# A two-layer retention and convolution decoder on eight cores: one PSUM bank for the retention's outputs, a fourth rotating bank, and more weights converted by GpSimd's DMA queue

## The diff under test

- Transposed queries and keys go to the rotating banks instead of bank 3. The outputs of the retention use bank 5 alone. In the retention's loop bank 7 is a fourth rotating bank.
- Five weight blocks of the convolution layer (`ug` 2 to 5 and the second `fm` block) are converted by the GpSimd DMA instead of being staged. There are 12 such blocks instead of 7, issued at 6 steps of the retention loop of group 1 (3 before), in two gate tiles and four sum steps of section (1,0).
- Row loads of the next section's norm are issued one step earlier; in the convolution loop their squares run ahead of a gate tile.
- The square of the mean comes from ScalarE instead of VectorE. The mean square of the output norm, and its power of -0.5 on GpSimd, are made right after the output projection instead of in the residual steps.

```diff
--- before.py
+++ after.py
@@ -251,8 +251,8 @@
             e.ret_keys(r + 1)
         if 4 <= s < 12:
             e.mem_scores(0, k, s - 4)
-        if after is not None and 9 <= s < 13:
-            e.norm_load(after[0], after[1], s - 9)
+        if after is not None and 8 <= s < 12:
+            e.norm_load(after[0], after[1], s - 8)
         if before is not None and s < 4:
             if s == 1:
                 e.residual_load(before[0], before[1], 3)
@@ -359,8 +359,10 @@
             e.mem_scores(1, k, 2 * cb + 1)
         if cb >= 2:
             e.ln_sum(k, cb - 2)
-        if after is not None and 5 <= cb < 9:
-            e.norm_load(after[0], after[1], cb - 5)
+        if after is not None and 4 <= cb < 8:
+            e.norm_load(after[0], after[1], cb - 4)
+        if after is not None and 6 <= cb < 10:
+            e.norm_square(after[0], after[1], cb - 6)
         if cb < 8:
             e.gate_in(k, 4 + cb)
         else:
@@ -372,11 +374,10 @@
             e.glu_store(k, 4 + cb)
         if 1 <= cb < 5:
             e.mem_turn(1, k, cb - 1)
-        if after is not None and 6 <= cb < 10:
-            e.norm_square(after[0], after[1], cb - 6)
-            e.norm_row(after[0], after[1], cb - 6)
         if cb >= 4:
             gate(1)
+        if after is not None and 6 <= cb < 10:
+            e.norm_row(after[0], after[1], cb - 6)
         if after is not None and after[0] == 0 and cb in (8, 9):
             e.rope_angle(after[1], cb - 8)
         if after is not None and after[0] == 0 and cb == 11:
@@ -662,7 +663,7 @@
             src = w_src(w)
             if src in s_cast or src in [w_src(x) for x in staged]:
                 continue
-            if src[:2] == ("out", 1) or src[:2] == ("fm", 1) and src[2] > 1:
+            if src[:2] == ("out", 1) or src[:2] == ("fm", 1) and src[2] > 0 or src[0] == "ug" and src[1] > 1:
                 s_cast[src] = sem("cast_" + "_".join(str(x) for x in src))
             else:
                 staged.append(w)
@@ -813,6 +814,7 @@
                 filled = [0] * 8
                 freed = [0] * 8
                 turn = [0]
+                in_loop = [False]
 
                 def fill(key, b):
                     if b in owed:
@@ -822,9 +824,10 @@
                     filled[b] += 1
                     N.banks[key] = (b, filled[b], b, freed[b])
 
-                def tile_bank(n=3):
+                def tile_bank():
+
                     turn[0] += 1
-                    return turn[0] % n
+                    return (0, 1, 2, 7)[turn[0] % (4 if in_loop[0] else 3)]
 
                 def mm(out, pairs):
                     ins = None
@@ -982,10 +985,12 @@
                     def ret_keys(self, r):
                         k, hp, c = r // 16, r % 16 // 4, r % 4
                         t.wait_ge(s_qk, N.at("qk", (k, hp, c)))
-                        fill(("rk", r), 3)
-                        turned(3, QK[hp % 2][:, c, :], 4).then_inc(s_full[3], 1)
+                        b = tile_bank()
+                        fill(("rk", r), b)
+                        turned(b, QK[hp % 2][:, c, :], 4).then_inc(s_full[b], 1)
 
                     def ret_scores(self, r):
+                        in_loop[0] = r % 16 < 15
                         t.wait_ge(*empty(("rk", r)))
                         fill(("sc", r), 4)
                         q = qkT[r % 2]
@@ -1002,15 +1007,15 @@
                         t.wait_ge(*empty(("v", k, hp, c)))
                         if not first:
                             t.wait_ge(s_stbf, N.at("stbf", r - 1 if c else r - 13))
-                        fill(("o", r), 5 + r % 2 * 2)
+                        fill(("o", r), 5)
                         for h in range(2):
-                            o = bank(5 + r % 2 * 2)[:, h * DV:(h + 1) * DV]
+                            o = bank(5)[:, h * DV:(h + 1) * DV]
                             ins = t.matmul(o, lhsT=ST[r % 2][:, h, :], rhs=v[:, c, h * DV:(h + 1) * DV],
                                            start=True, stop=first)
                             if not first:
                                 ins = t.matmul(o, lhsT=q[:, h, :], rhs=state_bf[:, 2 * hp + h, :],
                                                start=False, stop=True)
-                        ins.then_inc(s_full[5 + r % 2 * 2], 1)
+                        ins.then_inc(s_full[5], 1)
                         fill(("d", r), 6)
                         for h in range(2):
                             ins = t.matmul(bank(6)[:, h * DV:(h + 1) * DV],
@@ -1161,9 +1166,6 @@
 
                     def ln_stats(self, k):
                         v.wait_ge(*empty(("lm", k)))
-                        v.tensor_tensor(out=VAR[:], in0=MEAN[:], in1=MEAN[:], op=ALU.mult).then_inc(s_ln, 1)
-                        N.up("ln", (k, 0))
-                        v.wait_ge(s_ln, N.at("ln", (k, 0)))
                         v.wait_ge(*full(("lq", k)))
                         v.scalar_tensor_tensor(out=RSTD[:], in0=bank(6), scalar=1.0 / BW, in1=VAR[:],
                                                op0=ALU.mult, op1=ALU.subtract).then_inc(s_free[6], 1)
@@ -1232,7 +1234,7 @@
                     def ret_out(self, r):
                         k, hp, c = r // 16, r % 16 // 4, r % 4
                         first = k % ngs == 0 and c == 0
-                        o2 = bank(5 + r % 2 * 2)[:, 0:2 * DV].rearrange("p (h v) -> p h v", h=2)
+                        o2 = bank(5)[:, 0:2 * DV].rearrange("p (h v) -> p h v", h=2)
                         d2 = bank(6)[:, 0:2 * DV].rearrange("p (h v) -> p h v", h=2)
                         v.wait_ge(*full(("o", r)))
                         for h in range(2):
@@ -1274,17 +1276,17 @@
                             v.tensor_tensor(out=otmp[c][:, 512 * nb:512 * nb + 512], in0=bank(4 + c),
                                             in1=gpost[:, L, 512 * nb:512 * nb + 512], op=ALU.mult
                                             ).then_inc(s_free[4 + c], 1)
+                            if nb == 1:
+                                v.tensor_tensor(out=o_rs[c], in0=o_ss[c][:, 0:1], in1=o_ss[c][:, 1:2], op=ALU.add
+                                                ).then_inc(s_on, 1)
+                                N.up("on", (L, k, c))
+                                v.wait_ge(s_on, N.at("on", (L, k, c)))
+                                v.tensor_scalar(out=o_rs[c], in0=o_rs[c], scalar1=1.0 / D, scalar2=EPS,
+                                                op0=ALU.mult, op1=ALU.add).then_inc(s_ms, 1)
+                                N.up("ms", ("op", L, k, c))
 
                     def residual(self, L, k, c):
                         i = xnum["r", L, k, c]
-                        v.wait_ge(s_sq, N.at("sq", ("op", L, k, 1, c)))
-                        v.tensor_tensor(out=o_rs[c], in0=o_ss[c][:, 0:1], in1=o_ss[c][:, 1:2], op=ALU.add
-                                        ).then_inc(s_on, 1)
-                        N.up("on", (L, k, c))
-                        v.wait_ge(s_on, N.at("on", (L, k, c)))
-                        v.tensor_scalar(out=o_rs[c], in0=o_rs[c], scalar1=1.0 / D, scalar2=EPS,
-                                        op0=ALU.mult, op1=ALU.add).then_inc(s_ms, 1)
-                        N.up("ms", ("op", L, k, c))
                         v.wait_ge(s_xl[i % 3], 16 * (i // 3 + 1))
                         v.wait_ge(*empty(("op", L, k, 1, c)))
                         v.wait_ge(s_rstd, N.at("rstd", ("op", L, k, c)))
@@ -1419,7 +1421,8 @@
 
                     def ln_stats(self, k):
                         a.wait_ge(*full(("lm", k)))
-                        a.activation(out=MEAN[:], in_=bank(5), func=AF.Copy, scale=1.0 / BW).then_inc(s_free[5], 1)
+                        a.activation(out=MEAN[:], in_=bank(5), func=AF.Copy, scale=1.0 / BW)
+                        a.activation(out=VAR[:], in_=bank(5), func=AF.Square, scale=1.0 / BW).then_inc(s_free[5], 1)
 
                     def ln_std(self, k):
                         a.wait_ge(*empty(("lq", k)))
@@ -1453,9 +1456,9 @@
                         if r >= 2:
                             a.wait_ge(*full(("tn", r - 2)))
                         for h in range(2):
-                            ins = a.activation(out=ON[r % 2][:, h * DV:(h + 1) * DV], in_=bank(5 + r % 2 * 2)[:, h * DV:(h + 1) * DV],
+                            ins = a.activation(out=ON[r % 2][:, h * DV:(h + 1) * DV], in_=bank(5)[:, h * DV:(h + 1) * DV],
                                                func=AF.Identity, scale=r_rs[r % 2][:, h:h + 1], bias=r_nb[r % 2][:, h:h + 1])
-                        ins.then_inc(s_free[5 + r % 2 * 2], 1)
+                        ins.then_inc(s_free[5], 1)
 
                     def mem_exp(self, L, k, i):
                         c, p = i // 2, i % 2
@@ -1487,8 +1490,9 @@
                         a.wait_ge(*full(("rk", r)))
                         if r >= 2:
                             a.wait_ge(*full(("o", r - 2)))
```

(21 more changed lines are left out.)

## The program it belongs to

```python
D_MODEL, BATCH, SEQ, MEM_LEN = 1024, 16, 2048, 256     # 8 retention heads of 128 (q, k) and 192 (v), chunks of 128
for i in range(2):                       # layer 0: retention; layer 1: causal depthwise convolution of width 31
    h = rmsnorm(x, norm_pre_g[i])
    if i == 0:
        q, k, v, xq, gate = split(h @ ret_w_in)        # widths 1024, 1024, 1536, 512, 2048
        branch = per_head_norm(chunkwise_retention(rotary(q), rotary(k) * 128 ** -0.5, v))
        # per chunk: scores = q k^T * decay; o = scores v + (q state) * xi; state = state * decay + (k * zeta)^T v
    else:
        u, g, xq, gate = split(h @ conv_w_in)          # widths 1536, 1536, 512, 2048
        branch = silu(layernorm(causal_conv31(u * sigmoid(g)) + dw_b))
    xa = softmax(xq mem_k^T * 128 ** -0.5) mem_v       # 4 heads over 256 memory rows
    y = concat(branch, xa) * silu(gate)
    x = x + rmsnorm(y @ w_out[i], norm_post_g[i])
```

## Baseline

| | |
|---|---|
| median of 3 runs | 2797.1 us (2796.61 to 2809.66) |
| the profiled execution, its own time | 2821.36 us |
| its span on the slowest core (core 5) | 2819.5 us; the cores span 2769.4 to 2819.5 us |
| busy on core 5: TensorE (PE) | 2369.3 us, 84% |
| ScalarE (ACT), VectorE (DVE), GpSimd (POOL) | 46%, 43%, 17% |
| mean granted TensorE clock, core 5 | 0.944 |
| moved by DMA | 526.11 MB, mean 187 GB/s |

### Its profile

The page is one execution under the profiler, slowest core; times in us unless marked ns, Lnnn a source line. Parts: engine busy times, 40 slices in busy tenths (PEclk is TensorE's granted clock), DMA queues, the critical chain, the costliest instruction groups (busy, mean ns, idle before and its releaser), DMA issues.

```text
span 2819.5 us, 49448 instructions; the slowest of 8 cores (2769.4 to 2819.5 us)
## 1 busy us (share of the span) xinstructions
PE 2369.3 (84%) x14864; PEld 1136.1 (40%) x14864; DVE 1222.9 (43%) x2970; ACT 1294.0 (46%) x2665; POOL 469.7 (17%) x846
## 2 busy tenths in 40 slices
PE   2778777668988998989988898989988998988885
PEld 1344343223443445434443345434453444433332
DVE  3254252305553267335553257235563257333424
ACT  3465362424463447344463447344463446444342
POOL 2343131111220014001220014001130013100000
PEclk9899899889999999999999999999999999999898
DMA  7985868985448644665447644664537744665653
GB/s 229 264 271 165 228 158 247 241 199 169 152 139 237 199 152 162 203 188 189 143 137 239 195 146 164 193 194 165 180 122 236 212 136 150 206 197 166 214 169 107
DMA packets 205518, 526.11 MB, mean 187 GB/s; under 512 B 24272, under 2 KB 121680, under 8 KB 179408
## 3 DMA queue, kind: packets, MB, share of 16 engines
q1 hardware_dynamic: 195936, 514.73, 58.5%
q0 software_dynamic: 7600, 7.41, 1.9%
q10 hardware_dynamic: 1728, 0.83, 0.1%
HBM read 453.55 MB, written 84.08 MB: 191 GB/s over the span
## 4 chain that ended last, share of the span: by engine, by line
PE 41%; DMA 21%; issue 9%; DVE 9%; ACT 8%; SPq 8%; POOL 3%; ACTq 1%; DVEq 0%; POOLq 0%
PE psum L832 23%; PE psum L1042 12%; DMA glu_s<-stage 12%; SPq L1792 4%; PE psum L838 2%; DMA X<-x 2%; PE psum L935 2%; DMA convT<-conv_w_in 2%; DMA convT<-ret_w_in 1%; DVE G L1139 1%; DVE convT L1173 1%; DMA convT<-ret_w_out 1%; DVE convT L1180 1%; ACT qkT L1490 1%; ACT ON L1456 1%
## 5 line engine op out<-in xcount | busy, mean ns | idle before, releaser
L832 PE MATMUL psum<-hT,WS 128*128 128x512 bf16 x4128 | 1013.2, 396 | 113.1 <-ACT yT L1389 44.0
L832 PEld LDWEIGHTS psum<-hT,WS 128*128 128x128 bf16 x4128 | 398.2, 101 | 633.9 <-issue 243.1
L1042 PE MATMUL psum<-WS,yT 128*128 128x512 bf16 x2048 | 455.3, 383 | 22.7 <-DVE yT L1187 15.8
L832 PE MATMUL psum<-WS,hT 128*128 128x384 bf16 (+1 forms) x2080 | 438.9, 364 | 38.2 <-ACT V L1366 22.8
L1525 POOL TENSOR_TENSOR small<-small,mhalf 128x1 f32<-128x1 f32 x132 | 77.4, 586 | 1412.6 <-DVE small L1285 939.6
L1042 PEld LDWEIGHTS psum<-WS,yT 128*128 128x128 bf16 x2048 | 201.0, 99 | 270.9 <-issue 37.9
L832 PEld LDWEIGHTS psum<-WS,hT 128*128 128x128 bf16 x2080 | 200.9, 100 | 227.7 <-issue 67.8
L1274 DVE TENSOR_TENSOR convT<-psum,gpost 128x512 f32<-128x512 f32 x128 | 88.5, 691 | 442.6 <-ACT junk L1305 441.8
L1548 POOL TENSOR_TENSOR QK<-G 128x512 bf16<-128x512 f32 x128 | 170.5, 1337 | 444.3 <-DVE G L1139 443.3
L1389 ACT ACTIVATE yT<-psum 128x512 bf16<-128x512 f32 x256 | 151.1, 597 | 159.7 <-PE psum L832 159.4
L1150 DVE SCALAR_TENSOR_TENSOR stage<-z,psum 128x512 bf16<-128x512 f32 x96 | 66.0, 687 | 352.7 <-ACT z L1398 352.7
(11 more groups left out here) (97 smaller groups left out, 2751.5 us busy)
## 6 DMA issues: line engine op xcount, KB each, us to landing
WS<-wo_s SPq DMA_DIRECT2D x60, 1024.0 KB, 6.3
WS<-wfm_s SPq DMA_DIRECT2D x52, 1024.0 KB, 7.5
G<-glu_s SPq DMA_DIRECT2D x384, 135.0 KB, 3.8
WS<-wug_s SPq DMA_DIRECT2D x42, 1024.0 KB, 6.1
X<-x SPq DMA_DIRECT2D x64, 512.0 KB, 7.5
X<-xm_s SPq DMA_DIRECT2D x64, 512.0 KB, 6.6
WS<-wqk_s SPq DMA_DIRECT2D x28, 1024.0 KB, 6.0
CW<-cw_s SPq DMA_DIRECT2D x96, 256.0 KB, 4.7
```

The source lines that it names most:

```text
L832: ins = t.matmul(out, lhsT=l, rhs=r, start=(i == 0), stop=(i == len(pairs) - 1))
L1042: ins = t.matmul(bank(b), lhsT=yT[:, OUT_ROWS[8 * h + i], h_cols(c)], rhs=w_tile(w)[:, i, :], start=(h == 0 and i == 0), stop=(h == 1 and ...
```

## Expected

The prediction took staging to set the pace in section (1,0), with TensorE waiting for GpSimd's conversions. Its terms, 15 - 1 + 5 = 19 us gained, gave 2778 us, range 2745 to 2808.

## Measured

The edit saved 1.0% of the run time.

The changed kernel takes 2774.16 us (median of 4 runs, 2766.76 to 2779.27) against 2799.82 us before: 25.7 us less, a ratio of 0.990 with a 95% interval of 0.9865 to 0.9936. Its profiled execution took 2771.66 us. That of the kernel before took 2821.36 us, some 20 us over its median, so the two profiles stand further apart than the times.

What follows compares the result with a forecast made beforehand.

Steps and rivals of the forecast that it cites:

- 15 us from the conversions: Section (1,0): five blocks leave staging; 17.3 us of waits plus 3 us idle, less 5 us for delayed loads, 15 us gained.
- 1 us lost by the banks: Retention loops: 6 us charged for outputs waiting on the normalisation, 5 us credited for freed banks, 1 us lost.
- 5 us from the small changes off TensorE's path: Earlier row loads, output norm and square of the mean shorten chains off TensorE, 5 us gained as an estimate.
- 17.3 us of waits for staged conversions: Section (1,0): TensorE's direct waits for GpSimd's conversions, 17.3 us, credited as gained.
- 3 us of idle time: Section (1,0): 3 us of the idle 18.9 us in the 50 us from 510 credited as gained.
- added traffic would cost only 5 us: Loop of group 1: loads delayed by the added traffic take back 5 us.
- the wait for the turned keys only moves to the scores: Retention loops: transposed keys leave bank 3, but scores need their copy directly after the output's transposes, so the wait moves.
- outputs wait 0.1 to 0.2 us a step for the normalisation: Retention loops: the single output bank makes each output wait for the previous normalisation, 0.1 to 0.2 us a step.
- the rival in which the single bank closes a loop longer than a step: Retention loops: output-normalisation-output loop costs 0.3 us in each of 120 steps, 36 us, making 2813 us; slower had chance 0.15.

## Afterwards

### Why the prediction was right on the time and wrong on its parts

The forecast was 2778 us, a gain of 19 us, made of 15 us from the conversions, 1 us lost by the banks and 5 us from the small changes off TensorE's path. Measured were 2774.16 us, a gain of 25.7 us. Direction and size are right, the size by luck: the conversions cost time instead of gaining 15 us, and one of the small changes alone gained more than twice the 5 us set down for all of them.

**The main cause is the output norm's statistics.** The sum, the scaling and the power of -0.5 of each row's mean square now follow the output projection instead of standing in the residual steps. Alone, on the kernel before, this gave a ratio of 0.9944 (0.9903 to 0.9985), some 16 us on the slowest core and 11.6 us in the mean of all cores. With it taken back from the whole change, the ratio was 0.9968 (0.9936 to 0.9999) where the whole had 0.990. The seven later convolution loops show where: 701.7 us before, 685.9 us with this alone, 680.6 us in the changed kernel, 702.9 us in it with the statistics back. The failed step of the prediction is its term of 5 us for chains "off TensorE". The chain isn't off it. At the start of each convolution loop TensorE's second score matmul waits for ScalarE's exponentials, these stand behind the copy of the convolution's first block, and that copy waits for the residual, which waited 0.81 us for GpSimd's power. Without the wait for the power, TensorE waits 3.37 us in place of 4.05 us.

**That 0.7 us is worth more than itself because of the clock.** TensorE idles for 3.4 to 4 us there, and then its granted clock can fall to the lower of its two levels, 1.2 GHz. The traces of all ten kernels agree on this, over 56 loop starts each (seven loops on eight cores). In the six kernels with the statistics in the residual steps the wait was 4.03 or 4.04 us in the mean, and the lower level came in the first 25 us of 55 or 56 of the 56 loops. In the four with the statistics moved it was 3.40 us, and the lower level came in 34 to 39 of the 56. The time at that level was 6.1 us a loop before and 3.9 us with the statistics alone moved; in the changed kernel it was 4.6 us, and 8.8 us in it with the statistics back. Four microseconds less at half speed give back about 2 us of work, by division. By the steps of the loop, the first two are 2.0 us shorter with the statistics moved within the changed kernel, 14 of its 22.3 us in seven loops. Another 7 us are at the step that starts a new block of feature weights, where TensorE waited 20.9 us in all in place of 25.6 us in the mean of the cores; why this wait shrank was not isolated. The Trainium skill's page "TensorE: Matmul & The Clock Gate" (Part 1, the HAM clock gate) says that the clock is set by how busy the engine has been recently and has two levels. The traces agree: the level fell during this wait or shortly after it, and no record of the ten kernels has another share than 0.5 or 1.0.

**The conversions cost time.** The step that failed: 17.3 us of waits for staged conversions and 3 us of idle time would go, and added traffic would cost only 5 us. With the conversions alone the kernel was slower, ratio 1.0056 (1.003 to 1.0081), and 16.4 us slower in the mean of all cores. In the stages, the convolution loop of section (1,0) became 19.8 us shorter, but the retention loop ahead of it 7.0 us and the stretch between them 17.5 us longer. The cost of the traffic was the term mis-sized: DMA engines were busy 0.97 of that retention loop in the changed kernel against 0.72 before, GpSimd's conversion of a block still staged waited 39.5 us at once for its float32 weights, and one wait of TensorE of 20.5 us for GpSimd's conversion stands in place of 17.3 us in two. With the five blocks staged again within the changed kernel the ratio was 0.9847 (0.9796 to 0.9897), so the change would probably be faster without this part. There it costs 3 us in the mean of all cores' spans, perhaps across two chips, and 4.3 us in the profiled executions; why it costs 16 us alone is open.

**The banks: the waits came as forecast, the gain in the loops did not.** The forecast was that the wait for the turned keys only moves to the scores, that outputs wait 0.1 to 0.2 us a step for the normalisation, and that all of it costs 1 us. In the six later retention loops of the slowest core the waits for the keys moved and shrank, from 48.0 to 33.8 us, and the new wait for the normalisation was 21.6 us, in six steps of each loop and 0.6 us each, which is 0.24 us a step over all 90. Yet with the banks alone these loops were 11.4 us shorter, with 12.4 us less busy time of TensorE and a granted clock of 1.00 instead of 0.991. So the rival in which the single bank closes a loop longer than a step is refuted. The convolution loops lost 4.4 us of it, with 9.1 us instead of 6.1 us at the lower clock at each start, though the wait there was the same 4.0 us; why was not isolated, and it shows that this wait alone doesn't set how long the lower level lasts. In time: 0.9986 (0.9965 to 1.0007), no difference that can be told.

**The convolution loop's order gave its gain back alone, and kept more of it in company.** The order is the other part of the 5 us term. With the earlier row loads and squares alone, TensorE's 27.5 us of waits for gate results in the seven loops vanished, and 31.8 us of waits for feature weights stood in place of 3.6 us; the loops were 5.1 us shorter. Ratio 0.9998 (0.9969 to 1.0027). In the changed kernel the same weights cost 23.7 us, and with the order put back in it the seven loops were 12.9 us longer. The time of that kernel, 0.9884 (0.9819 to 0.9949), is too uncertain to confirm it.

What stays open: the four parts run alone add up to a ratio of 0.9984, the whole is 0.990, and the intervals only nearly cover the gap. The traces say that the parts act together. In the seven later convolution loops the statistics were worth 15.8 us alone and 22.3 us in company, the order 5.1 and 12.9 us. With the conversions in, the statistics and the order each take another 5 to 6 us off the convolution loop of section (1,0) (134.8 and 133.7 us without them, 128.5 us with both). The square of the mean on ScalarE and the earlier row loads in the retention loop were not run alone.

### What to carry to other kernels

Small operations between two other engines are not off the path because they are short: follow what releases the bottleneck engine at each stage's start, and ask which of those links could have run one stage earlier. When a wait is removed, look for the one right behind it, as the 27.5 us for gate results became 31.8 us for weights, and judge a part in company too: that order was worth 5.1 us alone and 12.9 us beside the other changes. Before you move conversions or loads ahead in time, look at what room the DMA engines have there; here they were at 0.72, went to 0.97, and the kernel with this alone was 16 us slower.

### What the runs showed of the hardware

In two kernels that differ by the statistics alone, a wait of TensorE of 3.4 us is followed by a mean of 4.6 us per loop at 1.2 GHz, and one of 4.05 us by 8.8 us, so a few tenths of a microsecond of idle time can cost several times their length. The lower level came in 38 of the 56 loops of the one and in all 56 of the other. The length is not the wait's alone: with the banks of the kernel before, waits of 4.0 us were followed by 5.4 to 6.3 us at 1.2 GHz.

The single table load in the chain took 1.28 us between the square and the exponentials, and it stands in this chain at each of the 56 starts of all ten kernels. The Trainium skill's page "ScalarE: Activation LUTs" (What ACT_TABLE_LOAD costs) states about 1283 ns for the load itself; the trace agrees. The same passage adds a drain of about 1380 ns, 2.66 us in all for a switch. The traces differ, and they decide: in the median of all loads the instruction before ended 18 ns ahead of the load and the next began 12 ns behind it, so a switch took 1.31 us here.
